# First modulation weights in seven buffers, x squared on arrival, four key blocks ahead of the own tile's products

**Profiler page.** The page is one execution under the profiler, slowest core; times in us unless marked ns, Lnnn a source line. Parts: engine busy times, 40 slices in busy tenths (PEclk is TensorE's granted clock), DMA queues, the critical chain, the costliest instruction groups (busy, mean ns, idle before and its releaser), DMA issues.

```text
span 474.0 us, 5679 instructions; the slowest of 8 cores (465.4 to 474.0 us)
## 1 busy us (share of the span) xinstructions
PE 408.2 (86%) x2163; PEld 310.4 (65%) x2163; DVE 334.7 (71%) x498; ACT 252.8 (53%) x349; POOL 88.3 (19%) x75
## 2 busy tenths in 40 slices
PE   0176599999999999998899897887997999998983
PEld 0053288678877766776577786656676888886762
DVE  0275265997799998346699946664785977988884
ACT  1754164486721302139776537553653867776772
POOL 1000130000156580239296300000000000000000
PEclk9989579999999999999999999998996999999999
DMA  8988933902012732578460099980865599999951
GB/s 200 318 287 242 290 138 91 333 22 89 1 51 80 301 108 84 145 247 285 166 208 17 0 308 323 338 319 0 307 236 214 188 313 322 335 334 341 324 237 44
DMA packets 23553, 96.99 MB, mean 205 GB/s; under 512 B 1899, under 2 KB 5086, under 8 KB 17382
## 3 DMA queue, kind: packets, MB, share of 16 engines
q1 hardware_dynamic: 23526, 96.63, 61.2%
HBM read 96.09 MB, written 0.54 MB: 204 GB/s over the span
## 4 chain that ended last, share of the span: by engine, by line
PE 65%; DVE 11%; DMA 11%; ACT 7%; issue 4%; POOL 1%; SPq 1%; DVEq 0%; ACTq 0%
PE pp L883 17%; PE pp L885 16%; PE pp L884 16%; DMA region<-in_w_ffn_down 5%; DVE rounded L454 4%; DMA region<-in_w_ada 3%; PE pp L1177 2%; DMA region<-in_b_ada 2%; ACT rounded L446 2%; PE pp L1035 2%; PE pp L878 2%; PE pp L1133 1%; PE pp L911 1%; PE pp L1117 1%; DMA region<-in_w_out 1%
## 5 line engine op out<-in xcount | busy, mean ns | idle before, releaser
L883 PE MATMUL pp<-rounded,rounded 128*128 128x512 f32 (+2 forms) x404 | 163.6, 405 | 11.1 <-DVE rounded L454 3.0
L884 PE MATMUL pp<-rounded,rounded 128*128 128x512 f32 (+2 forms) x404 | 156.9, 388 | 0.0
L885 PE MATMUL pp<-rounded,rounded 128*128 128x512 f32 (+2 forms) x404 | 156.7, 388 | 0.0
L454 DVE TENSOR_TENSOR rounded<-region,rounded 128x1024 fp32r<-128x1024 f32 (+1 forms) x110 | 129.9, 1228 | 29.3 <-ACT rounded L446 29.0
L446 ACT ACTIVATE rounded<-region 128x1024 fp32r<-128x1024 f32 (+1 forms) x118 | 115.6, 1023 | 55.1 <-PE pp L885 19.1
L883 PEld LDWEIGHTS pp<-rounded,rounded 128*128 128x128 f32 x404 | 77.4, 192 | 41.6 <-issue 17.4
L885 PEld LDWEIGHTS pp<-rounded,rounded 128*128 128x128 f32 x404 | 77.4, 192 | 15.8
L884 PEld LDWEIGHTS pp<-rounded,rounded 128*128 128x128 f32 x404 | 77.6, 192 | 15.1 <-issue 1.4
L1462 DVE TENSOR_SCALAR_CACHE_REDUCE region<-region,ss 128x1024 bf16<-128x1024 f32 x32 | 40.9, 1279 | 1.1
L878 PE MATMUL pp<-ident,region 128*128 128x128 f32 x114 | 17.8, 307 | 12.7 <-DVE region L1336 9.9
L454 POOL TENSOR_TENSOR rounded<-region,rounded 128x1024 fp32r<-128x1024 f32 x8 | 19.8, 2489 | 40.6 <-ACT rounded L446 40.6
(11 more groups left out here) (239 smaller groups left out, 506.4 us busy)
## 6 DMA issues: line engine op xcount, KB each, us to landing
region<-in_w_ada SPq DMA_DIRECT2D x24, 1024.0 KB, 9.3
region<-in_w_in SPq DMA_DIRECT2D x17, 1024.0 KB, 5.9
region<-in_w_gate_up SPq DMA_DIRECT2D x16, 1024.0 KB, 7.0
region<-in_w_ffn_down SPq DMA_DIRECT2D x11, 1024.0 KB, 12.6
region<-in_w_gate_up SPq DMA_DIRECT2D x8, 768.0 KB, 9.0
region<-in_x SPq DMA_DIRECT2D x9, 512.0 KB, 8.9
region<-in_w_out SPq DMA_DIRECT2D x4, 1024.0 KB, 14.0
region<-in_w_branch_rec SPq DMA_DIRECT2D x2, 1024.0 KB, 15.4
```

Source lines behind the costliest of these rows:

```text
L454: engine.tensor_tensor(p["lo"], p["raw"], p["hi"].bitcast(F32), ALU.subtract).then_inc(lo_dve if name == "dve" else lo_pool, 1)
L883: pe.matmul(out, ah, bh, start=start, stop=False)
L884: pe.matmul(out, ah, bl, start=False, stop=False)
L885: return pe.matmul(out, al, bh, start=False, stop=stop)
```

**Timings so far.**

| | us |
|---|---|
| median of 3 executions | 477.42 (477.38 to 479.17) |
| profiled execution, own time | 475.67 |
| profiled execution, span of the slowest core (core 0) | 474.0 |
| spans of the 8 cores | 465.4 to 474.0 |
| PE busy in the span | 408.2 (86%) |
| DVE busy | 334.7 (71%) |
| ACT busy | 252.8 (53%) |
| DMA read | 96.09 MB, 204 GB/s over the span |
| PE busy from 0 to 40 us, 40 to 60, 60 to 85 | 15.01, 10.42, 24.98 |
| granted PE clock in the same stretches | 0.96, 0.72, 0.89 |

**Task.**

```python
c_act = silu(c)
mod = (c_act @ w_ada + b_ada)                    # (1, 6144)
sh1, sc1, g1, sh2, sc2, g2 = split(mod, 6)
h = rmsnorm(x, norm1_w) * (1.0 + sc1) + sh1      # all 1024 rows
proj = h @ w_in
cq, k, v, ki, wi, rq, rf, ri, rg, gates = split(proj, IN_POINTS)
cq = rmsnorm(cq, q_norm_w)                       # 256 wide, own rows only
q, qi = cq @ w_uq, cq @ w_uq_idx
# index scores from qi, ki, wi choose 256 keys per row; attention over them,
# a gated recurrence (rq, rf, ri, rg), gates, w_out, a feed-forward part, norms
```

**Modification.** Slots: "ada1" blocks 0 to 6 get a slot each (C0 and two new ones, S0 and S1, in memory that the gates use later); block 7 takes block 2's. The queue issues blocks 0 to 6 and "first" 0 without waiting for a product or for the table of bias rows. ACT squares x ahead of the activation of c. PE turns 12 of the 16 groups of x before it sums the first two blocks, and the last four before the other six. Index keys of row blocks 0 to 3 come ahead of the own tile's products; their shift is summed in two halves. The queries follow on the first block of keys and values, and each later block comes one step earlier against the index scores.

```diff
     for k in range(KD):
-        chunk(("ada1", k), ("A2", "A3", "A0", "A1", "R1", "A2", "A0", "A1")[k], (1, 2 * D), ..., summed=(rows_summed, k + 1))
+        chunk(("ada1", k), ("A2", "A3", "A0", "A1", "C0", "S0", "S1", "A0")[k], (1, 2 * D), ..., summed=(rows_summed, k + 1))
+    tenant["C0"] = (shift_full, 4)
...
-    chunk("uq", "A1", (4, 512), ...)
-    chunk("kv", "A0", (KD, 2 * P), ...)
+    chunk("uq", "A0", (4, 512), ...)
+    chunk("kv", "A1", (KD, 2 * P), ...)
...
-        load_x(range(0, 3))
+        load_x(range(0, 4))
...
-        load_x(range(3, NT))
-        sp.wait_ge(brow_ready, 1)
-        sp.dma_start(bias_d, brow).then_inc(stored, 16)
-        load(*[("ada1", k) for k in range(5)])
+        load_x(range(4, NT))
+        load(*[("ada1", k) for k in range(4)])
         sp.dma_start(valid[:, :], T["tile_valid"]).then_inc(valid_loaded, 16)
-        load(("ada1", 5), ("first", 0), ("ada1", 6), ("ada1", 7), ("first", 1), "kv", "uq")
-        sp.wait_ge(tr_full, 16)
+        load(*[("ada1", k) for k in range(4, 7)], ("first", 0), ("ada1", 7), ("first", 1), "kv", "uq")
+        sp.wait_ge(brow_ready, 1)
+        sp.dma_start(bias_d, brow).then_inc(stored, 16)
+        sp.wait_ge(rows_summed, 7)
...
-        act.wait_ge(vcol_ready, 1)
-        act.activation(c_act[:, :], vcol[:, V_C:V_C + KD], ACT.Silu).then_inc(cact_ready, 1)
-        act.wait_ge(start_full, 2)
-        act.activation(brow, bank[6][0:NH, 0:384], ACT.Copy).then_inc(brow_ready, 1)
         for t in range(NT):
             act.wait_ge(x_loaded[t // 2], 32)
             link(act.activation(junk, x_tok[:, t, :], ACT.Square, accum_out=ss[:, t:t + 1]))
...
+        act.wait_ge(vcol_ready, 1)
+        act.activation(c_act[:, :], vcol[:, V_C:V_C + KD], ACT.Silu).then_inc(cact_ready, 1)
+        act.wait_ge(start_full, 2)
+        act.activation(brow, bank[6][0:NH, 0:384], ACT.Copy).then_inc(brow_ready, 1)
...
+        act.wait_ge(mod_ready, 1)
+        for k in range(3):
+            index_weights_hi(k)
         own_rounded(0)
+        index_weights_hi(3)
+        own_rounded(1)
         first_hi(2)
-        own_rounded(1)
         first_hi(3)
-        for k in range(KD):
+        for k in range(4, KD):
             index_weights_hi(k)
...
-        turn_x(range(0, 8))
+        turn_x(range(0, 12))
         pe.wait_ge(wide_ready, 1)
         sum_rows(0)
         sum_rows(1)
-        turn_x(range(8, 12))
-        sum_rows(2)
-        sum_rows(3)
         turn_x(range(12, 16))
-        for k in range(4, KD):
+        for k in range(2, KD):
             sum_rows(k)
...
-        sum_shift(slice(0, P), lambda k: first_weights(k)[0][:, SPLIT:])
+        sum_shift(slice(0, P), lambda k: first_weights(k)[0][:, SPLIT:], range(4))
+        pe.wait_ge(x_lo_ready, 16)
+        for k in range(4):
+            index_keys(k)
         for k in range(KD):
...
             last = product(bank[6][:, 0:SPLIT], own_hi[:, k, :], own_lo[:, k, :], hi[:, 0:SPLIT], lo[:, 0:SPLIT], k == 0, k == KD - 1)
+            if k == 3:
+                last.then_inc(ring_used, 2)
         last.then_inc(tile_done, 1)
+        sum_shift(slice(0, P), lambda k: first_weights(k)[0][:, SPLIT:], range(4, KD))
         pe.wait_ge(slot_full[chunks["kv"]["slot"]], chunks["kv"]["full"])
-        sum_shift(slice(P, 3 * P), lambda k: kv_weights(k)[0])
+        sum_shift(slice(P, 3 * P), lambda k: kv_weights(k)[0], range(KD))
+        for k in range(4, KD):
+            index_keys(k)
...
+        keys_values(0)
+        queries()
         for pair in range(NIH // 2):
-            keys_values(pair)
+            keys_values(pair + 1)
             index_logits(pair)
-        for k in range(4, KD):
+        for k in range(5, KD):
             keys_values(k)
...
-            if hf == 0:
+            if hf:
                 dve.wait_ge(cact_ready, 1)
                 dve.wait_ge(consts_ready, 2)
                 dve.tensor_copy(c_wide[:, :, 0], c_act[:, :]).then_inc(wide_ready, 1)
...
-        for k in range(KD):
-            ins = dve.tensor_scalar(own_raw[:, k, :], own_raw[:, k, :], mod[:, 8 + k:9 + k], mod[:, k:k + 1], ALU.mult, ALU.add)
-            if k % 4 == 3:
-                ins.then_inc(own_scaled, 1)
+        index_rest(0)
+        index_rest(1)
+        own_scale(0)
+        index_rest(2)
+        own_scale(1)
+        own_rest(0)
+        index_rest(3)
+        own_rest(1)
+        for k in range(4, KD):
+            index_rest(k)
```

More of the change, by code:

```diff
@@ L141, in emit @@
     lb_tmp = at(O_SG + 3072, RW)
-    bk_sb, rb_sb = at(O_SG + 3584, 384)[0:NB, :], at(O_SG + 3968, NH)[0:NB, :]
+    bk_sb, rb_sb = at(O_VV + 2560, 384)[0:NB, :], at(O_VV + 2944, NH)[0:NB, :]
     cqT, wi = at(O_VV + 2048, 2, P), at(O_VV + 2304, NIH)
@@ L323, in emit @@
     x_loaded = [sem(f"x_loaded{i}") for i in range(NT // 2)]
-    offsets = {"A0": O_ADA, "A1": O_ADA + SLOT, "A2": O_SPLIT, "A3": O_SPLIT + SLOT, "R0": O_RAW, "R1": O_RAW + SLOT, "C0": O_ACC}
+    offsets = {"A0": O_ADA, "A1": O_ADA + SLOT, "A2": O_SPLIT, "A3": O_SPLIT + SLOT, "R0": O_RAW, "R1": O_RAW + SLOT, "C0": O_ACC,
+               "S0": O_SG, "S1": O_SG + SLOT}
     offsets.update({f"B{i}": O_HI + SLOT * i for i in range(6)})
@@ L329, in emit @@
     slot_full = [sem(f"slot_full{i}") for i in range(len(offsets))]
-    fills, tenant = [0] * len(offsets), {"C0": (shift_full, 3)}
+    fills, tenant = [0] * len(offsets), {}
     chunks, pieces = {}, []
@@ L364, in emit @@
     for k in range(KD):
-        chunk(("ada1", k), ("A2", "A3", "A0", "A1", "R1", "A2", "A0", "A1")[k], (1, 2 * D), rows_of(w_ada, k, 1, 0, 2 * D), summed=(rows_summed, k + 1))
+        chunk(("ada1", k), ("A2", "A3", "A0", "A1", "C0", "S0", "S1", "A0")[k], (1, 2 * D), rows_of(w_ada, k, 1, 0, 2 * D), summed=(rows_summed, k + 1))
+    tenant["C0"] = (shift_full, 4)
     for q in range(2):
         chunk(("first", q), f"R{q}", (4, W_FIRST), rows_of(T["w_first"], 4 * q, 4, 0, W_FIRST), [2 * W_FIRST] * 2, FIRST_RING, ("pool",))
-    chunk("uq", "A1", (4, 512), T["w_both_uq"].rearrange("(k p) c -> p k c", p=P), [SLOT])
-    chunk("kv", "A0", (KD, 2 * P), rows_of(w_in, 0, KD, C_K, 2 * P), summed=(keys_used, KD))
-    REC_SLOTS = (("R0", "R1"), ("A1", "A0"))
+    chunk("uq", "A0", (4, 512), T["w_both_uq"].rearrange("(k p) c -> p k c", p=P), [SLOT])
+    chunk("kv", "A1", (KD, 2 * P), rows_of(w_in, 0, KD, C_K, 2 * P), summed=(keys_used, KD))
+    REC_SLOTS = (("R0", "R1"), ("A0", "A1"))
     for i, (name, c0) in enumerate((("rf", C_RF), ("ri", C_RI))):
@@ L379, in emit @@
         ada_chunk(k, 0, ("C0", "C0", "C0", "R0", "R1", "C0", "R0", "R1")[k], (early_summed, k + 1))
-    GATE_SLOTS = ("R0", "R1", "C0", "A1", "A0")
+    GATE_SLOTS = ("R0", "R1", "C0", "A0", "A1")
     late = [((name, q), (4, RW), rows_of(w_in, 4 * q, 4, c0, RW)) for name, c0 in (("rq", C_RQ), ("rg", C_RG)) for q in range(2)]
@@ L417, in kv_weights @@
         return chunks["kv"]["dst"][:, k, :], kv_hi[:, k, :], kv_lo[:, k, :]
-    kv_lo = at_r(offsets["A0"], KD, 2 * P)
+    kv_lo = at_r(offsets["A1"], KD, 2 * P)
     def branch_pieces(j):
@@ L478, in _ @@
         sp.dma_start(bk_sb, T["bucket_steps"]).then_inc(const_loaded, 16)
-        load_x(range(3, NT))
+        load_x(range(4, NT))
+        load(*[("ada1", k) for k in range(4)])
+        sp.dma_start(valid[:, :], T["tile_valid"]).then_inc(valid_loaded, 16)
+        load(*[("ada1", k) for k in range(4, 7)], ("first", 0), ("ada1", 7), ("first", 1), "kv", "uq")
         sp.wait_ge(brow_ready, 1)
         sp.dma_start(bias_d, brow).then_inc(stored, 16)
-        load(*[("ada1", k) for k in range(5)])
-        sp.dma_start(valid[:, :], T["tile_valid"]).then_inc(valid_loaded, 16)
-        load(("ada1", 5), ("first", 0), ("ada1", 6), ("ada1", 7), ("first", 1), "kv", "uq")
-        sp.wait_ge(tr_full, 16)
+        sp.wait_ge(rows_summed, 7)
         sp.dma_start(lbr, T["lb_logits"].rearrange("(o l) c -> o l c", o=1).broadcast_to([P, 2, RW])).then_inc(lb_loaded, 16)
@@ L541, in _ @@
             pool.tensor_tensor(lo, raw, hi.bitcast(F32), ALU.subtract).then_inc(lo_pool, 1)
-        pool.wait_ge(shift_full, 3)
+        pool.wait_ge(shift_full, 4)
         pool.memset(at(O_ACC + 3 * D, 2 * HALF), 0.0).then_inc(rows_cleared, 1)
@@ L662, in _ @@
         act.activation(cqn, bank[6][:, 0:LORA], ACT.Copy, scale=rstd[:, 17:18]).then_inc(cqn_ready, 1)
-        act.wait_ge(shift_full, 2)
+        act.wait_ge(shift_full, 3)
         act.activation(shift_rows, bank[7][:, 0:3 * P], ACT.Copy).then_inc(rows_kept, 1)
@@ L931, in _, with sum_shift @@
         last.then_inc(cols_full, 1)
-        def sum_shift(columns, rows_of_k):
-            for k in range(KD):
+        def sum_shift(columns, rows_of_k, ks):
+            for k in ks:
                 s = k % 4
@@ L937, in sum_shift, with index_keys @@
             last.then_inc(shift_full, 1)
-        pe.wait_ge(wide_ready, 2)
-        for q in range(2):
-            c = chunks[("first", q)]
-            pe.wait_ge(slot_full[c["slot"]], c["full"])
```

(64 more changed lines are left out.)

**After the run.** Run time went up by 4.1%.

The changed kernel takes 497.93 us (median of 4 executions, 496.54 to 511.17) against 477.40 us before: 1.0407 of it, 95% interval 1.0378 to 1.0437. The profiled execution took 496.54 us; its slowest core is core 2 with a span of 494.8 us.

The account below looks back on a forecast made before the run. Until about 60 us the w_ada blocks and what follows on them were taken as the bound, then PE; -3.8 (modulation earlier) - 1.4 (restart) + 0.5 (wait) = -4.7 us gave 472.7 us, between 469.5 and 476.0.

Parts of the forecast that it names:

- The bound to 60 us: Start of the kernel: w_ada blocks and what follows on them bind until about 60 us, their transfer from 39.94 to 51.99.
- an empty queue from 34 to 38 us: w_ada transfers: filling the hole is worth 3.4 us; the modulation was taken 3.8 us earlier in all.
- PE restarts 1.4 us sooner: Behind the modulation: keys first needs one weight block's high and low part, 1.4 us, instead of 2.8 us; 1.4 us won.
- An earlier start carries to the end: From PE's restart on: PE hardly waits until about 200 us, so the lead stays, less 0.5 us for index scores.
- The clock is neutral: PE after its restart: wide keys run in the 1.2 GHz stretch, own products at 2.4 GHz behind it; no net cost.
- The way to the slower side: Transfers and early keys: last block still lands at 52 us, low clock lasts through 24 key matmuls; about 479.5 us.

Follow-up runs that it names:

- the loads alone: The kernel before with the change's slots, queue order, early squares and order of transposes, old order behind the modulation: 480.68 us, 0.9935; again 488.76 us, 0.9939.
- the order alone: The kernel before with only the new order of products behind the modulation; old slots, queue and start kept: 493.48 us, 1.0043 of before.

**Why the prediction was wrong.**

**The main cause.** The forecast was 472.7 us, within 469.5 and 476.0; 497.9 were measured. The kernel is 4% slower than before because PE's granted clock falls to 0.81 of 2.4 GHz early on some of the cores and stays there for some 158 us. In the profile four cores fell at 119 us and ended at 490.7 us in the mean; the four that stayed at 1.00 ended at 469.9. The difference is 20.8 us, and the loss against before is 20.5. Of this lag 20.2 us arose between the fall and its end: there the matmuls of the four went from 0.3 us ahead of the others' to 19.9 us behind. A clock 0.19 lower over 158.6 us would cost 30 us if all of PE's time went with the clock. But wide matmuls start 0.262 us apart at 0.81 and 0.227 at 1.00 (medians of that stretch), so 13% fewer fit into a given time, which over 158.6 us I estimate at 21 us. The same program, compared once more where before took 485.9 us, took 1.033 of it, with all eight cores down from 78 to 80 us for 160 us.

**Which part of the change brings it.** On the chips of the comparisons a core whose clock falls only late, from about 326 us, has a mean clock of 0.90 to 0.92; a core under 0.866 is taken as one that fell early. On one chip the kernel before had such a core in none of 11 executions, the new slots, queue and early squares alone in none of six, the new order of products alone in three of six (500 to 511 us), and the whole change, with one set of transposes moved one block later, in five of six. On another chip it was none of 11 and two of 12 for the kernel before, none of ten for the loads alone and five of five for the whole change. So the order of the products behind the modulation makes the early fall frequent; it is not confined to that order, as the old one had it twice. Whether the loads add to it is open: three of six and five of six are too close to tell, and no hit execution of the order alone was profiled.

The loads alone took 0.9935 and 0.9939 of before on the two chips. The second ratio rests on four of ten executions; the other six had cores at 0.867 to 0.877, which fell at a time that no profile shows, and the median of all ten, 488.8 us, is above the 485.2 of before.

**What sets it off in that order is open.** A new pause of 1.75 us at 111 us is not needed: with the transposes of v moved behind one more weight block that pause was gone, five of six executions still took 497 us and more, and the profiled fall came at 80 us. Only for the first chip's fall at 119 us is this not tried. PE's unbroken run from 56 to 78 us is not needed: with a pause of 2.65 us put ahead of the queries, and 3.4 us at half clock behind it, the fall came at 83 to 85 us instead of 78 to 80. One burst of 32 query matmuls is not needed: cut in two, it left the fall at 77 to 79 us on all cores, on a chip that held it for 12 to 15 us only. With the loads, keys first without the later queries was hit in two of eight executions, later queries without keys first in one of six. Cores in step are not enough: with the loads alone the cores reached full clock within 3.8 us of each other, and in that profile none fell before 325 us.

**Step by step.**

- The bound to 60 us is the w_ada transfer, and an empty queue from 34 to 38 us can be filled: right. On core 0 the last block's sum began at 46.43 instead of 52.03 us, 5.6 us earlier where 3.8 was forecast. Core 0 had been the latest core, though; in the mean of the eight that sum began 2.9 us earlier.
- PE restarts 1.4 us sooner after the modulation with keys first: right. From the turning of the modulation's columns to the first product core 0 took 3.81 us instead of 5.25.
- An earlier start carries to the end, less a wait of 0.5 us: this step failed even at full clock. The first product starts 4.3 us earlier in the mean of the cores, the transposes of v only 1.6 us, and the four cores that kept the full clock ended at 469.9 us in the mean, where the eight of before ended at 470.5. PE came to waits that its lateness had covered: 1.8 us instead of 1.0 for the index scores, whose results ACT and DVE were slow to take, and 1.75 us for v, which ACT made ready. With the loads alone those waits stayed as before and the transposes of v came 3.8 us earlier. The new order alone took 1.0043 of before (1.0018 to 1.0067) in the three executions without the early fall: its sooner restart was worth nothing at the end.
- The clock is neutral: this step failed, and it is the one that turned the sign. The prediction weighed only the 1.2 GHz stretch, which did get 2.4 us shorter on core 0 (52.98 to 56.3 us instead of 60.02 to 65.7). It took 2.4 GHz for granted from there; the profile of before showed 1.00 on core 0 up to 322 us. What came in its place was 0.81 for 158 us on four cores, worth 20 us.
- The way to the slower side was named as late transfers and a longer 1.2 GHz stretch, at 479.5 us. The transfers were not late. A third level of the clock, for a third of the kernel, was not among the cases.

The Trainium skill, "TensorE: Matmul & The Clock Gate", section "Seeing it yourself", names a peak-current limiter that takes a whole die to 13/16 of the clock. The level agrees with the 0.81 of these traces (13/16 is 0.8125). The reach does not: cores 2 and 3 fell while cores 0 and 1 of the same die kept 1.00, so the measurement says pairs of cores. That this limiter is what acted here, no run shows.

**What to carry to other kernels.**

When all cores run PE densely, read the granted clock of every core, not of the slowest alone, before trusting a gain of one per cent: here a reordering forecast to win 5 us cost 20 us through the clock, and nearly the same order of work, on a chip that gave the clock back after 12 to 15 us, was no slower than the kernel before. Time the parts of a change apart and in several executions, since a fall that comes in half of them shows in no single profile. And an earlier start is only worth what the next engine in line can follow: of 4.3 us at its first product PE kept 1.6 us by 113 us.

**What the runs showed of the hardware.**

- The clock has a level of 0.81 that comes by pairs of cores (0 and 1, 2 and 3, ...), nearly at one time on both cores of a pair and for the same length: 158.4 us on both cores 2 and 3, 158.9 us on 6 and 7, in two other profiles with a fall near 80 us 158.8 to 161.3, in one with a pause put in 159.3 to 161.0. On one chip the holds were 4 to 15 us between 77 and 252 us, and came again and again.
- The same kernel before took 477.4, 483.9, 485.2, 485.9 and 489.4 us in five comparisons; its profile on the first chip shows no 0.81, and on the others most of its cores had mean clocks of 0.89 to 0.93.
- While the clock is at 0.81, wide matmuls follow each other every 0.262 us instead of 0.227: their spacing grows by 15%, less than the clock's period, which grows by 23%.
- A pause of 2.65 us of PE was followed on all eight cores by 3.4 us at a clock of 0.50.
